# Turned tokens from memory, contiguous weights and a new order in the mixers of a two-layer decoder

**Trace summary.** The page is one execution under the profiler, slowest core; times in us unless marked ns, Lnnn a source line. Parts: engine busy times, 40 slices in busy tenths (PEclk is TensorE's granted clock), DMA queues, the critical chain, the costliest instruction groups (busy, mean ns, idle before and its releaser), DMA issues.

```text
span 1699.6 us, 31581 instructions; the slowest of 8 cores (1689.5 to 1699.6 us)
## 1 busy us (share of the span) xinstructions
PE 1609.9 (95%) x10521; PEld 961.0 (57%) x10521; DVE 1165.3 (69%) x1941; ACT 717.8 (42%) x1384; POOL 325.7 (19%) x236
## 2 busy tenths in 40 slices
PE   4799999989999999999989999999999999999995
PEld 3577777855454444444566676777544444445442
DVE  2477777777666556667878877876776556566677
ACT  4477676653221111123376667776522111212233
POOL 3111222110270000012512221112005400000043
PEclk9999999999999999999999999999999999999998
DMA  9930000463263330342170000006524712330022
GB/s 172 167 125 2 2 2 2 64 124 110 43 90 54 50 51 5 46 68 36 23 112 2 2 2 13 1 2 91 134 83 63 109 22 32 50 50 1 13 88 111
DMA packets 83063, 94.07 MB, mean 55 GB/s; under 512 B 2592, under 2 KB 67160, under 8 KB 82908
## 3 DMA queue, kind: packets, MB, share of 16 engines
q0 software_dynamic: 41728, 52.43, 21.9%
q1 hardware_dynamic: 41180, 39.63, 7.6%
HBM read 126.51 MB, written 17.97 MB: 85 GB/s over the span
## 4 chain that ended last, share of the span: by engine, by line
PE 78%; DVE 8%; DMA 4%; issue 4%; ACT 3%; POOL 2%; DVEq 0%; another core or an unknown queue 0%; ACTq 0%; POOLq 0%; SPq 0%
PE ps L589 27%; PE ps L564 25%; PE ps L457 16%; PE ps L531 4%; DMA WIN<-w_in 3%; PE ps L465 2%; DMA S0f<-sh 2%; PE ps L540 1%; DVE R L1008 1%; POOL GG L1384 1%; DVE Bt L1063 1%; PE ps L447 1%; DVE ST L1013 1%; DVE ST L1012 1%; POOL RST L1397 1%
## 5 line engine op out<-in xcount | busy, mean ns | idle before, releaser
L564 PE MATMUL ps<-XT,F 128*128 128x512 bf16 (+1 forms) x2560 | 485.9, 347 | 2.7 <-ACT XT L880 2.7
L589 PE MATMUL ps<-F,HID 128*128 128x512 bf16 x2176 | 484.0, 380 | 3.7 <-DVE HID L1318 2.5
L970 ACT ACTIVATE SQ<-ps 128x512 f32<-128x512 f32 (+1 forms) x320 | 169.9, 533 | 685.9 <-PE ps L564 682.6
L457 PE MATMUL ps<-XTc,WIN 128*128 128x256 bf16 (+1 forms) x3456 | 380.3, 268 | 15.6 <-DMA WIN<-w_in 13.5
L1318 DVE SCALAR_TENSOR_TENSOR HID<-ps,SQ 128x512 bf16<-128x512 f32 (+2 forms) x320 | 196.7, 617 | 254.3 <-ACT SQ L970 252.5
L564 PEld LDWEIGHTS ps<-XT,F 128*128 128x128 bf16 x2560 | 228.9, 98 | 241.2 <-issue 3.4
L589 PEld LDWEIGHTS ps<-F,HID 128*128 128x128 bf16 x2176 | 211.9, 98 | 255.6 <-issue 7.9
L457 PEld LDWEIGHTS ps<-XTc,WIN 128*128 128x128 bf16 x3456 | 321.2, 98 | 59.2 <-issue 17.5
L1290 DVE TENSOR_TENSOR R<-ps,R 128x512 f32<-128x512 f32 x408 | 276.6, 688 | 63.1 <-PE ps L589 62.5
L1407 POOL TENSOR_TENSOR R<-R,LNB 128x1024 f32<-128x1024 f32 x33 | 81.3, 2486 | 189.9 <-PE ps L564 155.2
L531 PE MATMUL ps<-WOUT,MIX 128*128 128x512 bf16 x512 | 113.1, 379 | 3.1 <-DVE MIX L1121 1.9
(11 more groups left out here) (132 smaller groups left out, 1465.8 us busy)
## 6 DMA issues: line engine op xcount, KB each, us to landing
F<-w_ff POOLq DMA_DIRECT2D x32, 1024.0 KB, 19.1
WIN<-w_in POOLq DMA_DIRECT2D x14, 1024.0 KB, 17.4
R<-xp SPq DMA_DIRECT2D x16, 512.0 KB, 10.0
S0f<-sh SPq DMA_DIRECT2D x32, 256.0 KB, 2.9
hs<-S0f SPq DMA_DIRECT2D x32, 256.0 KB, 3.0
yp<-R SPq DMA_DIRECT2D x16, 512.0 KB, 2.7
WOUT<-w_out POOLq DMA_DIRECT2D x2, 2048.0 KB, 49.5
LNG<-ln_g SPq DMA_DIRECT2D x4, 512.0 KB, 11.9
```

The lines of the kernel that those rows point to most:

```text
L457: ins = pe.matmul(ps[t.bank][:, k * n:(k + 1) * n], lhsT=WIN[blk][:, dk, col:col + 128], rhs=XTc[s % 2][:, dk, 0:n], start=dk == 0, stop=d ...
L564: ins = pe.matmul(ps[t.bank][:, 0:128 * k], lhsT=F1[f][:, dk, fc * 128:(fc + 1) * 128], rhs=XT[b][:, dk, 0:128 * k], start=dk == 0, stop=d ...
L589: ins = pe.matmul(ps[t.bank][:, 0:512], lhsT=hid[:, fk, j * 128:(j + 1) * 128], rhs=F2[f][:, fk, half * 512:(half + 1) * 512], start=u == ...
L970: act.activation(out=SQ[fc % 2][:, 0:128 * k], in_=ps[t.bank][:, 0:128 * k], func=AF.Square).then_inc(sq_done, 1)
```

**Starting point.**

| what | value |
|---|---|
| time, median of 3 (lowest to highest) | 1702.15 us (1701.28 to 1702.6) |
| time of the profiled execution | 1701.15 us |
| span of its slowest core | 1699.6 us (cores 1689.5 to 1699.6) |
| TensorE matmul busy | 1609.9 us (95%) |
| VectorE busy | 1165.3 us (69%) |
| ScalarE busy | 717.8 us (42%) |
| GpSimd busy | 325.7 us (19%) |
| DMA engines busy, slices of 42.5 us from the start | 9, 9, 3, 0, 0, ... tenths |
| moved in those slices | 172, 167, 125, 2, 2, ... GB/s |
| `w_in` block, 1024 KB on chip, issue to landing | 17.4 us (median of 14) |

**Computes.**

```python
def _layer(x, s_hgrn, conv_buf, ...):            # twice, float32 in and out
    proj = x @ w_in                              # 1024 -> 7 x 512
    q, f_pre, i_val, g, gate_b, gate_c, h = split(proj)
    qh = silu(q); vh = i_val                     # 4 heads of 128
    log_f = logaddexp(log(lb), log1p(-lb) + log_sigmoid(f_pre)); kh = -expm1(log_f)
    # S_t = diag(f_t) S_{t-1} + k_t outer v_t,  o_t = S_t^T q_t
    o, s_new = _hgrn2(qh, log_f, kh, vh, s_hgrn)
    o = o * rsqrt(mean(o * o) + RMS_EPS) * onorm_g * silu(g)
    u = gate_c * h
    yc = gate_b * causal_conv3(conv_buf, u)
    x = layer_norm(ALPHA * x + concat(o, yc) @ w_out)
    hid = square(relu(x @ w_ff1))                # 1024 -> 4096
    x = layer_norm(ALPHA * x + hid @ w_ff2)
    return x, s_new, u[:, -2:]
```

**Change tried.** Layer 0 no longer transposes its tokens. The host also hands over the tokens already turned (`xtp`, `xts`), and GpSimd's queue loads them straight into `XTc`, as bfloat16, one pair ahead. The plain tokens are loaded into `R` behind the output weights, and the first residual waits for them. All large weights are rearranged on the host so that each partition's part is one run in memory. In both layers the values of the first tile go ahead of the key transposes, and in the first pair those of both tiles. VectorE's gate products go ahead of the first norm's statistics. In the first pair of layer 1 the scaling of the last four tiles of layer 0 is spread over the pair.

```diff
@@ planner; the same order in the TensorE program @@
-                t.take("kt", (l, s), 4, 15)
-                t.take("sc", (l, 2 * s), 3, 30)
-                for i in tiles_of(s):
-                    t.take("v", (l, i), 16, 20)
-                xt(l, s + 1)
-                t.take("sc", (l, 2 * s + 1), 3, 30)
+                t.take("v", (l, 2 * s), 16, 20)
+                if s == 0:
+                    t.take("v", (l, 1), 16, 20)
+                t.take("kt", (l, s), 4, 15)
+                t.take("sc", (l, 2 * s), 2, 30)
+                if s > 0:
+                    t.take("v", (l, 2 * s + 1), 16, 20)
+                if l > 0:
+                    xt(l, s + 1)
+                t.take("sc", (l, 2 * s + 1), 2, 30)
@@ TensorE: what it waits for ahead of a pair @@
+            def tokens_ready(l, s):
+                if l == 0:
+                    pe.wait_ge(xt_ld[s % 2], 16 * (s // 2 + 1))
+                else:
+                    pe.wait_ge(xtc_done, 2 * (tiles_of(s)[-1] + 1))
...
-                if l == 0:
-                    x_transposes(0, 0)
...
-                    pe.wait_ge(xtc_done, 2 * nT(l, i1))
+                    tokens_ready(l, s)
@@ ScalarE, a pair @@
+                    value_copy(l, 0, i)
+                    if s == 0:
+                        value_copy(l, 1, i1)
                     t = T["kt", l, s]
                     act.wait_ge(kt_mm, t.nth)
...
+                    norm_late = l > 0 and s == 0
                     if s > 0:
                         first_norm(l, i - 2, 2)
-                    elif l > 0:
-                        second_norm(l - 1, 12, 4)
+                    if norm_late:
+                        rstd(12, 4, (mv2_done, n2(l - 1, NPT - 1)))
                     h_copy(l, s, 0, NS)
                     last_tap(l, s, 0, NS)
+                    if norm_late:
+                        second_scale(l - 1, 12)
                     squares(l, i)
                     state_copy(l, i1)
+                    if norm_late:
+                        second_scale(l - 1, 13)
@@ VectorE @@
             def first_residual(l, i):
+                if l == 0:
+                    dve.wait_ge(x_ld[i // 2], 16 * len(tiles_of(i // 2)))
...
-                        for k in (i - 2, i - 1):
-                            first_statistics(l, k)
-                    elif l > 0:
-                        for k in range(12, NPT):
-                            second_shift(l - 1, k)
...
                     gate_products(l, s, 0, NS)
+                    if s > 0:
+                        first_statistics(l, i - 2)
                     gate_products(l, s, 1, NS)
                     masked_scores(l, s, 0, i)
                     if s > 0:
-                        for k in (i - 2, i - 1):
-                            first_shift(l, k)
+                        first_statistics(l, i - 1)
+                        first_shift(l, i - 2)
+                        first_shift(l, i - 1)
+                    elif l > 0:
+                        for k in range(12, NPT):
+                            second_shift(l - 1, k)
                     masked_scores(l, s, 1, i1)
@@ GpSimd: loads @@
             def load_win(l, b):
-                pool.dma_start(out=WIN[b][:], in_=w_in[l][:, b * 512:(b + 1) * 512].rearrange("(k p) n -> p k n", p=128),
-                               max_dma_last_dim=8192).then_inc(win_ld[b], 16)
+                pool.dma_start(out=WIN[b][:], in_=w_in[l, b]).then_inc(win_ld[b], 16)
+
+            def load_tokens(s):
+                if s < LAST:
+                    pool.dma_start(out=XTc[s % 2][:], in_=xtp[s]).then_inc(xt_ld[s % 2], 16)
+                else:
+                    pool.dma_start(out=XTc[s % 2][:, :, 0:128], in_=xts).then_inc(xt_ld[s % 2], 16)
...
+            load_tokens(0)
             for b in (WF, WQ, WG, WI, WC, WH, WB):
                 load_win(0, b)
+            load_tokens(1)
             load_wout(0)
...
+                    if l == 0 and s > 0:
+                        pool.wait_ge(zb_mm, T["zb", l, s - 1, 1].nth)
+                        load_tokens(s + 1)
...
                     if l > 0 and 0 < s < 5:
+                        pool.wait_ge(racc_done, 2 * nT(l, 2 * s - 2) - 1)
                         second_bias(l - 1, 11 + s)
@@ SyncE: loads of the plain tokens @@
-            load_x(0)
...
-            sp.wait_ge(win_ld[WQ], 16)
-            load_x(1)
-            sp.wait_ge(win_ld[WB], 16)
-            load_x(2)
             sp.wait_ge(wout_ld, 16)
+            load_x(0)
             load_gain(ln1_g, 0)
-            for s in range(3, NSUP):
+            for s in range(1, NSUP):
                 load_x(s)
```

More of the change, by code:

```diff
@@ L118, in plan_banks @@
     for l in range(DEPTH):
-        if l == 0:
-            xt(0, 0)
         for s in range(NSUP):
@@ L216, in build_program @@
     xs = din("xs", [128, D])
+    xtp = din("xtp", [LAST, 128, 8, NS])
+    xts = din("xts", [128, 8, 128])
     sh = din("sh", [DEPTH, 16, NH, 128, 128])
     sc = din("sc", [DEPTH, 16, 2, CW_])
-    w_in = din("w_in", [DEPTH, D, PW])
+    w_in = din("w_in", [DEPTH, 7, 128, 8, 512])
     lb_logits = din("lb_logits", [DEPTH, HW])
@@ L222, in build_program @@
     onorm_g = din("onorm_g", [DEPTH, HW])
-    w_out = din("w_out", [DEPTH, D, D])
+    w_out = din("w_out", [DEPTH, 128, 8, D])
     ln1_g = din("ln1_g", [DEPTH, D])
     ln1_b = din("ln1_b", [DEPTH, D])
-    w_ff1 = din("w_ff1", [DEPTH, D, DFF])
-    w_ff2 = din("w_ff2", [DEPTH, DFF, D])
+    w_ff1 = din("w_ff1", [DEPTH, 8, 128, 8, 512])
+    w_ff2 = din("w_ff2", [DEPTH, 8, 128, 4, D])
     ln2_g = din("ln2_g", [DEPTH, D])
@@ L350, in build_program @@
     win_ld = [sm("win_ld%d" % b) for b in range(7)]
+    xt_ld = [sm("xt_ld%d" % k) for k in range(2)]
     x_ld = [sm("x_ld%d" % s) for s in range(NSUP)]
@@ L434, in fresh @@
                     pe.wait_ge(sem, each * t.before[1])
+            def tokens_ready(l, s):
[3 more added lines that the diff above has]
+                    pe.wait_ge(xtc_done, 2 * (tiles_of(s)[-1] + 1))
             def x_transposes(l, s):
                 for j, i in enumerate(tiles_of(s)):
[L438 to L441, removed]
+                    pe.wait_ge(ln2_done, n2(l - 1, i))
                     for half in range(2):
@@ L658, in pe_program @@
                         project("zg", zg_mm, WG, l, s, p, NS)
-                    key_transposes(l, s)
-                    scores(l, s, 0, i)
                     if s == 0:
@@ L663, in pe_program @@
                     values(l, s, 0, i)
-                    values(l, s, 1, i1)
-                    x_transposes(l, s + 1)
+                    if s == 0:
+                        values(l, s, 1, i1)
+                    key_transposes(l, s)
+                    scores(l, s, 0, i)
+                    if s > 0:
+                        values(l, s, 1, i1)
+                    if l > 0:
+                        x_transposes(l, s + 1)
                     scores(l, s, 1, i1)
@@ L683, in pe_program @@
                     project("zb", zb_mm, WB, l, s, 1, NS)
-                pe.wait_ge(xtc_done, 2 * nT(l, NPT))
+                tokens_ready(l, LAST)
                 project("zf", zf_mm, WF, l, LAST, 0, 128)
@@ L833, in state_copy, with value_copy @@
                 act.copy(out=Sb[i % 2][:], in_=Sst[:]).then_inc(sb_done, 1)
+            def value_copy(l, j, i):
+                t = T["v", l, i]
+                act.wait_ge(v_mm, t.nth)
+                act.activation(out=VTOK[:, j, :], in_=ps[t.bank][:], func=AF.Copy).then_inc(vtok_done, 1)
             def h_copy(l, s, p, n):
@@ L866, in first_norm, with second_scale @@
                                    scale=RSTD[:, i:i + 1]).then_inc(ln1_done, 1)
+            def second_scale(l, i):
+                act.wait_ge(shift2_done, n2(l, i))
+                act.activation(out=R[:, i, :], in_=R[:, i, :], func=AF.Copy,
+                               scale=RSTD[:, i:i + 1]).then_inc(scl_done, 1)
             def second_norm(l, t0, k):
@@ L870, in second_norm @@
                 for i in range(t0, t0 + k):
-                    act.wait_ge(shift2_done, n2(l, i))
-                    act.activation(out=R[:, i, :], in_=R[:, i, :], func=AF.Copy,
-                                   scale=RSTD[:, i:i + 1]).then_inc(scl_done, 1)
+                    second_scale(l, i)
             def ff_transposed(l, b, dks):
@@ L889, in act_program @@
             for l in range(DEPTH):
-                if l == 0:
-                    x_transposed(0, 0)
                 for s in range(LAST):
@@ L918, in act_program @@
                              ).then_inc(ktok_done, 1)
[L919 to L923, removed]
+                    if s > 0:
+                        value_copy(l, 1, i1)
+                    if l > 0:
+                        x_transposed(l, s + 1)
+                    norm_late = l > 0 and s == 0
                     if s > 0:
                         first_norm(l, i - 2, 2)
-                    elif l > 0:
```

(37 more changed lines are left out.)

**Outcome.** Run time went down by 1.4%.

The changed kernel takes 1678.51 us (1678.4 to 1678.98) against 1702.15 us, a ratio of 0.9862 with a 95% interval of 0.9843 to 0.9882. That is 23.6 us less; 1675 us was predicted. In some executions the cores of one die or of both run at a lower granted clock (down to 0.86 instead of 0.99) and the time is some per cent longer; every measured time here is a median of the other executions.

A forecast was written before the change was run, and what follows sets the result against it. The prediction took TensorE, busy 95% of the span, to bound the kernel, except for the first weight loads at the start. 1702.15 - 11.4 - 9 - 7 = 1674.8 us, predicted as 1675 us, range 1660 to 1688.

The forecast's parts named there:

- Order of the mixers: Mixers of both layers: values ahead of key transposes and gate products ahead of statistics win a third of 20.0 us, 7 us.
- Transposes of layer 0: Layer 0's steady stages: 6.5 groups of sixteen token transposes, 1.75 us each on TensorE, no longer run; 11.4 us gained.
- what TensorE no longer does in a steady stage is time gained: Steady stages: TensorE work removed there shortens the kernel, as the chain of waits runs through its matmuls; used for 11.4 us.
- Start: Loads before the first projections: fewer bytes ahead and longer runs gain about 4 us if byte-limited, up to 15 if packet-limited; 9 taken.
- The feared side: First residual waits some 10 us for plain tokens, bank plan costs 1.4 us in each of sixteen pairs: 1723 us; slower 0.04.

**Why the prediction was right in sum and wrong in its terms.**

The forecast of 1675 us, 1702.15 less 11.4 for transposes, 9 for the start and 7 for the order, was 3.5 us below the measured 1678.5. None of the three terms was the right size: two were 15.3 us too large together, and one that was too small and gains that stood in no term made up for 10.9 of it. That the sum came out is luck.

**The main cause of the gain is layer 1's mixer, 11.55 of some 23 us, and most of that is a single wait for GpSimd.** Before the change GpSimd added a bias to a 128x1024 tile (2.35 us) just while VectorE formed the key argument (what ScalarE turns into the keys) from two SBUF inputs, and that instruction lasted 2.68 us instead of 0.69, in four pairs of the mixer. The change makes GpSimd wait for the first residual. With that wait alone added to the kernel before, the kernel took 1692.9 us instead of 1700.9, and layer 1's pairs 265.3 us instead of 273.35; without it, the changed kernel took 1685.8 us. This line of the diff had no term in the prediction.

**Order of the mixers, taken as 7 us: 11.55 came in layer 1, and the reason was not the one given.** The prediction read TensorE's waits of 20.0 us (score banks held until the residual, mask, keys, gate products) and meant to win a third back by order. It took the waits by what TensorE was held by, and did not ask why VectorE came late in four pairs. The wait for score banks, 7.3 us in four places, was the trace of the four stalled key arguments: it was gone when GpSimd's wait alone was added to the kernel before. The order itself gave 3.6 us in layer 1 and cost 4.5 in layer 0.

**Transposes of layer 0, taken as 11.4 us: 0.1 came.** The matmul work did go (each of the seven pairs does without its transposes, 1.75 us in a full group), but the step "what TensorE no longer does in a steady stage is time gained" was wrong. Before the change the next limit stood less than a group of transposes, 1.75 us, behind TensorE: ScalarE had the scalings of the first norm ahead of its copy of the projected h block in its queue, and with TensorE earlier, the copy, the convolution's input, the squares and the mean square wait for them. With the old order kept, the turned tokens saved 4.6 of the 11.4 us. The new order puts VectorE's statistics behind gate products and the mask; the norm's scalings start 0.5 us later in a pair than with the old order, and 4.5 of the 4.6 us were given back. With those scalings moved behind the squares on ScalarE in layer 0 alone, the seven pairs took 241.8 us instead of 249.2, and the kernel 1673.1 us instead of 1678.5. Even so 7.5 of the 11.4 us came, and the cause of the rest stays open.

**Start, taken as 9 us: 5.05 came.** The range given for it, 4 to 15 us, held; the middle was too high. With the weights strided again and the tokens turned, the start gave up 2.7 us. TensorE still waits 13.7 us for the blocks of the projection, as long as before (13.5): it starts on them earlier (17.99 us instead of 18.98) and waits for the same stream. The seventh block's projection began at 54.90 us instead of 58.29, and the wait of 1.27 us for the output weights is gone; first two lines from before, then one from after:

```profile
58.29 3.44 PE L457 MATMUL ps<-XTc,WIN 128*128 128x256 bf16 x16 [2.04 <-DMA WIN<-w_in]
76.46 3.83 PE L531 MATMUL ps<-WOUT,MIX 128*128 128x512 bf16 x17 [1.27 <-DMA WOUT<-w_out]
...
54.90 3.55 PE L467 MATMUL ps<-XTc,WIN 128*128 128x256 bf16 x16 [1.05 <-DMA WIN<-w_in]
```

**Not in the sum at all: 4.85 us where the sample states meet the feed-forward weights** (3.45 in layer 0, 1.4 in layer 1). In the first feed-forward units TensorE waits for sample states loaded while feed-forward weights also come in (layer 0, slowest core; TensorE's wait for the states' copy and that copy's wait for the load, before and after):

```profile
PE ps L612 <- ACT Sb L887: 2.9, 1, 2.9
ACT Sb L887 <- DMA S0f<-sh: 9.3, 5, 4.9
...
PE ps L622 <- ACT Sb L907: 1.1, 1, 1.1
ACT Sb L907 <- DMA S0f<-sh: 5.7, 3, 3.1
```

With the strided layout back, 3.05 and 1.4 us of this were lost, and TensorE's wait on that run's slowest core was 3.3 us again. The two stretches took 123.65 to 124.5 and 120.9 to 122.3 us in all three kernels with strided weights, and 120.2 to 120.6 and 119.4 to 119.5 us in all four with contiguous ones. A block of feed-forward weights lands in a median of 13.4 us after the change (middle of the eight cores' medians), 14.7 with the strided layout back and 15.4 before; the 14.8 and 19.1 of the two pages are those of the slowest cores alone.

**The feared side hardly occurred.** The prediction feared that the plain tokens, loaded behind the output weights, hold VectorE for some 10 us at the first residual, and that the new bank plan costs 1.4 us in each pair. On seven of eight cores pair 1, the first to need the tokens, lasted 35.56 us, no more than the pairs after it (35.4 to 35.9). On core 2 the residual did wait for them, 2.6 us, and the pair lasted 37.30 us:

```profile
DVE R L1035 <- DMA R<-xp: 2.6, 1, 2.6
```

The new order with its bank plan cost 4.5 us in the seven pairs of layer 0, some 0.6 us in each, and nothing in layer 1.

**What to carry to other kernels.**

Work taken off the busiest engine is worth only the distance to the next limit: in pairs of 35.7 us, taking 1.75 us off TensorE gave 0.8 us with the old order and 0.2 with the new one, because another engine's queue, worked off in order, came next. Moving an instruction that nobody waits for at once behind one that somebody does was worth 7.4 us, more than that work alone had given. Where a change has several parts, give each line that makes an engine wait a term of its own. Look for one instruction whose longest time is several times its median (691/693/2682 ns here) and see what runs beside it; the wait that shows on the busiest engine is only the end of that chain. Here it paid to move another engine's background work to a stretch where its neighbour reads one input from PSUM.

**What was not expected of the hardware.**

A VectorE instruction with two SBUF inputs that starts 0.21 us into a GpSimd addition ends 0.54 us after it: 2.68 us instead of 0.69. Four residuals with one PSUM input kept their 2.47 us beside the same addition. The loads on GpSimd's queue, which turn float32 into bfloat16, used 9104 packets for 56.89 MB with contiguous weights and 43920 for the same bytes with the strided layout back. For nearly five times fewer packets a block of feed-forward weights landed in 13.4 us instead of 14.7 (middle of the eight cores' medians), and the start, where the DMA engines are busy nine tenths of the time in either kernel, gained 2.7 us.
